# First modulation by quarters with joint u and q pieces, an fp32 gather, and expert 6's second down piece loaded early

## The chip, the cores and the metric

One core of a Trainium2 chip runs the whole program. The metric is device time in microseconds: three timed runs of the kernel before, and one profiled execution whose trace is read here. The engines are TensorE (PE; PEld is its weight load), VectorE (DVE), ScalarE (ACT), GpSimd (POOL) and SyncE (SP), which issues nearly all DMAs.

## The reference

One layer of a hybrid decoder block on 256 tokens of width 1024, in fp32. Cut to what matters:

```python
mod = silu(c) @ w_ada + b_ada                       # 6 x 1024 values
sh1, sc1, gt1, sh2, sc2, gt2 = split(mod, 6)
h = rms_norm(x, g_mix) * (1 + sc1) + sh1
u, q, k, v, ga, gb = split(h @ w_in, ...)           # 512, 512, 512, 512, 1024, 1024 columns
y_a = glu(gelu(s5(u)) @ w_glu)                      # state space branch
y_b = attention(rotary(q), rotary(k), v) @ w_attn_o # one causal block of 256 keys
x = x + gt1 * ((sigmoid(ga) * y_a + sigmoid(gb) * y_b) @ w_out)
h2 = rms_norm(x, g_ffn) * (1 + sc2) + sh2
top4, weights = softmax_top4(h2 @ w_router + b_router)   # of 32 experts
for e, rows in experts:                                  # rows gathered for expert e
    gate, up = split(h2[rows] @ w_gu[e] + b_gu[e])       # w_gu[e] 1024 x 2048
    act = (clip(up) + 1) * min(gate, 7) * sigmoid(1.702 * min(gate, 7))
    moe[rows] += weights * (act @ w_down[e] + b_down[e]) # w_down[e] 1024 x 1024
out = rms_norm(x + gt2 * moe, g_final)
```

## The kernel before

**Loads.** SP issues the weights in the order of the list `order` (lines 339 to 343), in pieces of 1 MB, into a ring of 12 slots (`ring`); a piece waits until the piece that held its slot twelve places earlier has been used (`wait_free`, line 405, on `w_used`, which counts in the order of `use_order`). The first eight pieces ("first") hold the columns of `w_ada` for shift 1 and scale 1, in an own layout; "in" pieces hold half of the rows of 512 columns of `w_in` (u is "in" 0 and 1, q is 2 and 3); then "ada", "ao", "glu", "out". The expert loop later uses the ring's slots 0 to 3 and 8 to 11 and two 4 MB stretches of the big tile `zone` for the gate-up weights (`gu_slots`, two buffers of 8 MB), and ring slots 4 to 7 for the down weights (two pieces of 2 MB). An expert's weights are 12 MB. SP's waits for the loop are the functions `next_gu`, `next_dn` and `next_fine_gu` (lines 485 to 498); each waits until the item that held the buffer has used it. Two rows of expert 4's second down piece (512 KB each) are loaded ahead of the loop, into `gate_mix` and `xn_tok`, after `x1` and `x_split` (lines 480 to 483).

**First modulation and u, q.** TensorE multiplies silu(c), spread over 32 columns, with the "first" pieces (`first_products`, line 573), in two halves of four pieces. Half 0 gives shift and scale for rows 0 to 511 of the model width, half 1 for the rest. For each half ScalarE copies the row out (`first_row_copy`), TensorE transposes it (`first_columns`), VectorE adds the bias and makes the scale (`first_modulation`), and VectorE and ScalarE write two blocks each of the modulated, transposed x (`hT`; `first_hidden`), from the transposes of `x_columns`. `proj(g, h)` (line 610) multiplies half h of the rows of column group g: u is group 0, q group 1, k group 2. The order on TensorE is written out (lines 599 to 608 and 734 to 744): products of half 0, u's first half, products of half 1 in between pieces of q's first half, then u's and q's second halves, then `proj(2, 0)`. Meanwhile VectorE and GpSimd build the state space's phase tables by doubling (`square`, `double`, `level`), with the state space's `coefficients` (line 1442) among it; lines 1476 to 1488 fix VectorE's order.

**Router and gather.** After the output projection, the tokens' normalized rows are split into three bf16 parts whose sum is the fp32 value (`xpart`, 1.5 MB of `zone` from column 16384): tokens 0 to 127 by lines 1275, 1277, 1706 and 1711, tokens 128 to 255 by lines 1294, 1299, 1740 and 1758. The gather for an expert multiplies each 128x128 block of tokens by features with a 0/1 matrix `pick` (128 tokens x 64 slots), so that `ps` bank 2 receives the expert's rows, transposed. For item 0 it is done in two halves: tokens 0 to 127 from the three parts (line 935), tokens 128 to 255 directly in fp32 (line 955). For every later item `gather` (line 968) runs all three parts of both halves.

**The loop.** An item is one expert with 64 slots; 32 experts are items 0 to 31. On TensorE an item (line 1038) is: bias rows (840), gate-up products in four pieces (1061), the previous item's combine (1029), `gather` for the next item, bias and position rows (1085, 1016), four transposes (1093), down products in two pieces (1108). VectorE and ScalarE work on the activation, the gathered rows' modulation and the sums beside it.

## Time and profile before

| | |
|---|---|
| median of 3 runs | 1164.39 us (1163.98 to 1164.95) |
| profiled execution, its own time | 1166.29 us |
| its span, first to last instruction | 1164.5 us |
| PE busy | 1126.0 us (97%) |
| DVE busy | 444.4 us (38%) |
| ACT busy | 136.3 us (12%) |
| POOL busy | 103.2 us (9%) |
| DMA | 459.40 MB, mean 395 GB/s |
| granted TensorE clock, mean | 0.996 |

Busy shares are averages over stages with different limits: a stage of loads and a modulation (to about 57 us), the mixers (to about 236 us), the router (to about 255 us) and the experts' loop, which takes three quarters of the span. An fp32 matmul of the program stands in the trace as two records, a bf16 one as one. Matmuls are pipelined, so the busy time of a group is less than its count times the mean of one.

### The profile page before, as it was taken

What the parts mean: (1) busy time and instruction counts of PE and PEld (TensorE: products, weight loads), DVE (VectorE), ACT (ScalarE), POOL (GpSimd) and SP (SyncE); (2) the same over time, 40 slices, a digit from 0 to 9 for tenths busy, and PEclk for the clock granted to TensorE, in tenths of its full rate; (3) what the DMA queues carried; (4) which work ended last, traced back from release to release, by engine and by line L of the source; (5) the groups of instructions that cost most, each with busy time, mean ns of one, the idle gap of its engine ahead of it and who ended that gap; (6) DMA issues with size and microseconds to landing.
All of it is one profiled execution on the core that took longest, in us unless ns stands there. A gap on an engine that the chain in (4) does not pass through costs nothing.

```text
span 1164.5 us, 16859 instructions
## 1 busy us (share of the span) xinstructions
PE 1126.0 (97%) x6852; PEld 490.1 (42%) x6852; DVE 444.4 (38%) x955; ACT 136.3 (12%) x296; POOL 103.2 (9%) x142
## 2 busy tenths in 40 slices
PE   8999999999999999999999999999999999999996
PEld 6547788544333333333333333333333333333332
DVE  6776758462232222333332223222222222222224
ACT  3113241141000000000000000000000000000002
POOL 6377730000000000000000000000000000000000
PEclk9999999999999999999999999999999999999998
DMA  9973379989999999999999999999999999999995
GB/s 374 389 287 109 109 287 390 419 321 423 426 428 425 429 429 431 431 430 430 431 430 432 430 432 431 429 427 432 431 431 430 432 432 431 431 431 422 428 424 214
DMA packets 41227, 459.40 MB, mean 395 GB/s; under 512 B 3716, under 2 KB 4232, under 8 KB 17896
## 3 DMA queue, kind: packets, MB, share of 16 engines
q1 hardware_dynamic: 40480, 458.09, 93.9%
q10 hardware_dynamic: 712, 0.81, 0.2%
q8 instruction: 26, 0.43, 0.1%
q14 instruction: 9, 0.07, 0.0%
HBM read 457.83 MB, written 1.05 MB: 394 GB/s over the span
## 4 chain that ended last, share of the span: by engine, by line
PE 77%; DMA 17%; DVE 3%; ACT 1%; issue 1%; SPq 1%; DVEq 0%
PE ps L1061 30%; PE ps L1108 16%; DMA ring<-in_w_gu 16%; PE ps L638 6%; PE ps L1029 4%; PE ps L973 3%; PE ps L635 3%; PE ps L822 2%; PE ps L1085 2%; PE ps L840 2%; PE ps L805 1%; PE ps L897 1%; DMA ring<-in_first 1%; PE ps L1093 1%; ACT tmp L1313 1%
## 5 line engine op out<-in xcount | busy, mean ns | idle before, releaser
L1061 PE MATMUL ps<-ring,zone 128*64 128x512 f32 x1024 | 227.0, 595 | 10.3 <-DMA ring<-in_w_gu 10.3
L1108 PE MATMUL ps<-ring,tmp 128*64 128x512 f32 x1016 | 225.1, 594 | 10.4 <-ACT tmp L1313 10.4
L1061 PE MATMUL ps<-zone 128*64 128x512 f32 x1024 | 227.2, 595 | 0.5 <-DMA zone<-in_w_gu 0.4
L1801 DVE TENSOR_TENSOR x_tok<-x_tok,ps 128x512 f32<-128x512 f32 x128 | 81.9, 682 | 260.6 <-PE ps L1029 259.3
L1061 PEld LDWEIGHTS ps<-ring,zone 128*64 128x64 f32 x1024 | 70.6, 137 | 162.5 <-issue 143.4
L1108 PEld LDWEIGHTS ps<-ring,tmp 128*64 128x64 f32 x1016 | 83.5, 137 | 131.3 <-issue 130.7
L1061 PEld LDWEIGHTS ps<-zone 128*64 128x64 f32 x1024 | 70.5, 137 | 153.5 <-issue 146.2
L1310 ACT ACTIVATE hT<-hT 128x256 f32<-128x256 f32 x64 | 24.0, 417 | 722.7 <-DVE hT L1816 722.7
L1816 DVE TENSOR_SCALAR hT<-ps 128x256 f32<-128x256 f32 x64 | 24.2, 420 | 190.7 <-PE ps L1061 190.7
L1795 DVE TENSOR_TENSOR tmp<-ps,zone 128x512 f32<-128x512 f32 x32 | 22.1, 692 | 162.5 <-PE ps L1108 162.5
L638 PE MATMUL ps<-hT,ring 128*128 128x256 f32 x320 | 73.9, 388 | 3.0 <-DVE hT L1468 1.9
L1029 PE MATMUL ps<-tmp,xn_tok 64*128 64x512 f32 x248 | 70.0, 641 | 0.0
L638 PEld LDWEIGHTS ps<-hT,ring 128*128 128x128 f32 x320 | 60.9, 194 | 13.5 <-issue 4.1
L973 PEld LDWEIGHTS ps<-ptmp,zone 128*128 128x128 bf16 x1488 | 45.1, 98 | 23.6 <-issue 23.6
L973 PE MATMUL ps<-ptmp,zone 128*128 128x64 bf16 x1488 | 48.8, 193 | 0.0
L635 PE MATMUL ps<-ring,hT 128*128 128x512 f32 x96 | 43.2, 598 | 0.0
L1029 PEld LDWEIGHTS ps<-tmp,xn_tok 64*128 64x128 f32 x248 | 18.7, 184 | 50.3 <-issue 50.3
L840 PE MATMUL ps<-cst,ptmp 32*64 32x512 f32 x256 | 34.8, 613 | 0.0
L1016 PE MATMUL ps<-cst,ptmp 32*64 32x512 f32 x128 | 34.4, 613 | 0.0
L1085 PE MATMUL ps<-cst,ptmp 32*64 32x512 f32 x128 | 34.4, 613 | 0.0
L1313 ACT COPY tmp<-ps 128x256 f32<-128x256 f32 x64 | 20.8, 375 | 86.3 <-PE ps L1093 86.3
L822 PE MATMUL ps<-zone,ring 128*128 128x256 f32 x128 | 28.2, 380 | 0.0
(328 smaller groups left out, 839.3 us busy)
## 6 DMA issues: line engine op xcount, KB each, us to landing
ring<-in_w_down SPq DMA_DIRECT2D x60, 2048.0 KB, 18.5
zone<-in_w_gu SPq DMA_DIRECT2D x23, 4096.0 KB, 27.6
ring<-in_w_gu SPq DMA_DIRECT2D x23, 4096.0 KB, 29.9
zone<-in_w_gu SPq DMA_DIRECT2D x14, 2048.0 KB, 13.4
ring<-in_w_gu SPq DMA_DIRECT2D x13, 2048.0 KB, 14.4
ring<-in_w_in SPq DMA_DIRECT2D x16, 1024.0 KB, 14.6
ring<-in_w_ada SPq DMA_DIRECT2D x16, 1024.0 KB, 12.4
ring<-in_w_gu SPq DMA_DIRECT2D x10, 1024.0 KB, 9.0
```

The costliest lines, as they stand in the source:

```text
L635: last = mm(ps[:, b + i, :], hT[:, k, P * i:P * i + P], w[:, kk, :], start=(k == 0), stop=(k == KD - 1))
L638: last = mm(ps[:, b + m // 2, (m % 2) * T:(m % 2) * T + T], w[:, kk, P * m:P * m + P], hT[:, k, :], start=(k == 0 and m % 2 == 0), stop=(k ...
L822: last = mm(ps[:, b + m // 2, (m % 2) * T:(m % 2) * T + T], w[:, kk, P * m:P * m + P], gluT[:, kk, :], start=(kk == 0 and m % 2 == 0), sto ...
L840: mm(ps[CAP * h:CAP * h + CAP, b, :], hotb[own, :], brow[own, 512 * h:512 * h + 512], start=True, stop=False, skip_group_check=True)
L973: last = mm(ps[:, 2, CAP * f:CAP * f + CAP], xpart[:, c, i, stored(f)], pick[:, i, :], start=(i == 0 and c == 0), stop=(i == TT - 1 and c ...
L1016: last = mm(ps[CAP * h:CAP * h + CAP, 5, :], hotb[3 * EXPERTS:P, :], brow[3 * EXPERTS:P, 0:2 * T], start=True, stop=True, skip_group_check ...
L1029: mm(ps[:, 6 + h, :], pickwT[half, P * t:P * t + P], ysb[half, :], start=True, stop=True).then_inc(S["comb_up"], 1)
L1061: last = mm(ps[CAP * h:CAP * h + CAP, b, :], hg[:, 2 * j + kk, :], w[:, kk, D * b + 512 * h:D * b + 512 * h + 512], start=False, stop=(j = ...
L1085: last = mm(ps[CAP * h:CAP * h + CAP, 3, :], hotb[own, :], brow[own, 512 * h:512 * h + 512], start=True, stop=False, skip_group_check=True)
L1108: last = mm(ps[CAP * h:CAP * h + CAP, 3, :], actT[:, q, j, :], row[:, 512 * h:512 * h + 512], start=False, stop=(j == DN_PIECES - 1 and q ...
L1313: nc.scalar.copy(actT[:, 2 * j:2 * j + 2].rearrange("p j h s -> p (j h s)"), ps[:, j, 0:T]).then_inc(S["actT_sb"], 1)
L1801: V.tensor_tensor(x_tok[:, t, 512 * h:512 * h + 512], x_tok[:, t, 512 * h:512 * h + 512], ps[:, bank + h, :], ALU.add).then_inc(S["comb_ad ...
```

## The change

Three things are changed together.

The first modulation goes by quarters of the model width. `first_layout` now packs two pieces a quarter; a new layout `pair_layout` packs u's and q's columns for two blocks of rows into one 1 MB piece ("uq" 0 to 3, in place of "in" 0 to 3). The load order is two "first" pieces, one "uq" piece, four times. On TensorE each quarter's products, transposes of x and transpose of the row stand among the u and q products of the quarter before (`pair`). VectorE's order is rearranged to match: `coefficients` comes after the first quarter, and `first_modulation` 1, 2, 3 stand between steps of the phase tables. Some early warm-up matmuls go (`WARM`'s later entries are not used any more).

The gather takes the normalized x in fp32 from `xn_tok` itself: two matmuls a block in place of six. `xpart`, its four splitting steps on VectorE and five on ScalarE, and their semaphores go; one ScalarE step writes the first half of `xn_tok` (line 1275 before). `pick` is fp32. Buffers that lay in `xn_tok` move: `pickwT` to `hT`, the weight rows to `ptmp`; the positions stay in `ps` bank 5, and TensorE's next positions wait for VectorE's use of them. The activation is written in place of `up`.

The zone that `xpart` held takes three of the four rows of expert 6's second down piece, `gate_mix` the fourth: 2 MB ahead of the loop instead of 1 MB for expert 4. Expert 6's piece is then skipped in the loop's loads (`fewer` shifts the count by one), and items 5 and 6 are written out on TensorE ahead of the hardware loop.

```diff
 def first_layout(w_ada):
-    w = w_ada[0, :, 0:2 * D].reshape(KD // 2, 2, P, 2, 2, RUN, P)
-    return np.ascontiguousarray(w.transpose(4, 0, 2, 1, 5, 3, 6).reshape(KD, P, SLOT))
+    w = w_ada[0, :, 0:2 * D].reshape(2, 4, P, 2, 4, T)
+    return np.ascontiguousarray(w.transpose(4, 0, 2, 1, 3, 5).reshape(KD, P, SLOT))
+
+def pair_layout(w_in):
+    w = w_in[0, :, 0:2 * W].reshape(4, 2, P, 2 * W)
+    return np.ascontiguousarray(w.transpose(0, 2, 1, 3).reshape(4, P, SLOT))
...
-    xpart = zone[:, 16384:19456].bitcast(BF16).rearrange("p (c i d) -> p c i d", c=3, i=TT)
+    early_rows = zone[:, 16384:20480].rearrange("p (q n) -> p q n", q=4)
...
-    order = several("first", 0, 1, 2, 3) + several("in", 0, 2) + several("first", 4, 5, 6, 7) + several("in", 1, *range(3, 15))
+    order = [("uq" if j == 2 else "first", q if j == 2 else 2 * q + j) for q in range(4) for j in (0, 1, 2)] + several("in", *range(4, 15))
...
-    EARLY = 4
+    EARLY = 6
...
             half_gu(1, 0, 0), half_gu(1, 0, 1), half_gu(1, 1, 1)
+            sp.dma_start(early_rows[:, 0:3], dn_rows(EARLY)[:, 1, 0:3]).then_inc(early_dn_in, 16)
             for j in range(4):
                 wait_free(PRE + 8 + j)
                 half_gu(1, 2 + j // 2, j % 2)
             half_gu(1, 1, 0)
             sp.wait_ge(S["x1"], 3)
-            sp.wait_ge(S["x_split"], 1)
-            for b in range(2):
-                sp.dma_start(early_rows[b], dn_rows(EARLY)[:, 1, 2 + b]).then_inc(early_dn_in, 16)
+            sp.dma_start(early_rows[:, 3], dn_rows(EARLY)[:, 1, 3]).then_inc(early_dn_in, 16)
...
-            proj(0, 0)
-            first_products(4)
-            for kk in range(3):
-                proj(1, 0, (kk,))
-                first_products(5 + kk)
-            proj(1, 0, (3,), (0, 1))
-            first_columns(1)
-            proj(1, 0, (3,), (2, 3))
-            proj(0, 1)
-            proj(1, 1)
+            for q in range(3):
+                pair(0, 2 * q)
+                pair(1, 2 * q)
+                first_products(2 * q + 2)
+                first_products(2 * q + 3)
+                x_columns(q + 1)
+                pair(0, 2 * q + 1)
+                first_columns(q + 1)
+                pair(1, 2 * q + 1)
+            pair(0, 6), pair(0, 7)
+            pair(1, 6), pair(1, 7)
             proj(2, 0)
...
             pe.wait_ge(S["pick_half"], 1)
-            pe.wait_ge(S["x_split"], 1)
+            pe.wait_ge(S["xh_set"], 1)
             for f in range(KD):
-                for c in range(3):
-                    mm(ps[:, 2 + f // 4, CAP * (f % 4):CAP * (f % 4) + CAP], xpart[:, c, 0, stored(f)], pick[:, 0, :],
-                       start=(f % 4 == 0 and c == 0), stop=False, skip_group_check=True)
+                mm(ps[:, 2 + f // 4, CAP * (f % 4):CAP * (f % 4) + CAP], xn_tok[:, 0, stored(f)], pick[:, 0, :],
+                   start=(f % 4 == 0), stop=False, skip_group_check=True)
...
                 for f in range(KD):
                     for i in range(TT):
-                        for c in range(3):
-                            last = mm(ps[:, 2, CAP * f:CAP * f + CAP], xpart[:, c, i, stored(f)], pick[:, i, :],
-                                      start=(i == 0 and c == 0), stop=(i == TT - 1 and c == 2), skip_group_check=True)
+                        last = mm(ps[:, 2, CAP * f:CAP * f + CAP], xn_tok[:, i, stored(f)], pick[:, i, :],
+                                  start=(i == 0), stop=(i == TT - 1), skip_group_check=True)
...
-                    pe.wait_ge(S["pw_sb"], i)
+                    pe.wait_ge(S["pwT_set"], i)
...
-                item(2 * q + 1, 1, q + 1, odd=q * 16 + 32)
-                item(2 * q + 2, 0, q + 2, odd=q * 16 + 48, early=(2 * q + 2 == EARLY))
-            with pe.Fori(FINE // 2, COARSE // 2) as q:
+                item(2 * q + 1, 1, q + 1, odd=q * 16 + 32, fewer=False)
+                item(2 * q + 2, 0, q + 2, odd=q * 16 + 48, fewer=False)
+            item(FINE, 1, EARLY // 2, fewer=False)
+            item(EARLY, 0, EARLY // 2 + 1, fewer=False)
+            with pe.Fori(EARLY // 2, COARSE // 2) as q:
...
             level(4)
-            square(V, link, 8, LOW)
             first_modulation(0)
-            double(V, link, 8, LOW, (tmp[:, 0], tmp[:, 1]))
-            level(16)
+            coefficients()
+            level(8)
+            square(V, link, 16, LOW)
+            first_modulation(1)
+            double(V, link, 16, LOW, scratch)
             level(32)
-            coefficients()
             square(V, link, T // 4, LOW)
-            first_modulation(1)
-            double(V, link, T // 4, LOW, (tmp[:, 0], tmp[:, 1]))
+            first_modulation(2)
+            double(V, link, T // 4, LOW, scratch)
+            square(V, link, T // 2, LOW)
+            first_modulation(3)
```

## Rows read from the trace of the kernel before

**Rows 1.** The page: what the DMAs moved, in 40 equal slices of 29.1 us.
```profile
GB/s 374 389 287 109 109 287 390 419 321 423 426 428 425 429 429 431 431 430 430 431 430 432 430 432 431 429 427 432 431 431 430 432 432 431 431 431 422 428 424 214
```

**Rows 2.** The chain that ended last, in order of time: start us, us, what.
```profile
300.73 1.51 PE ps L973 x48
...
328.44 1.51 PE ps L973 x48
...
875.93 7.09 PE ps L1061 x32
...
895.97 38.35 DMA ring<-in_w_gu
934.37 7.09 PE ps L1061 x32
```

**Rows 3.** TensorE's waits: who for whom, us in total, times, longest.
```profile
PE ps L1061 <- DMA ring<-in_w_gu: 10.3, 8, 1.5
...
PE ps L638 <- DVE hT L1468: 1.9, 1, 1.9
...
PE ps L1061 <- DMA zone<-in_w_gu: 0.4, 1, 0.4
```

**Rows 4.** Busy us by stretch: length, PE, PEld, DVE, ACT, POOL, PEclk, DMA, GB/s.
```profile
311.20:338.90 27.70, 27.37 (x174) 9.94 (x172) 8.23 (x19) 1.88 (x5) 0.00 (x0) 1.00 1.00 427
...
896.00:954.00 58.00, 54.44 (x345) 19.74 (x341) 16.45 (x38) 3.77 (x10) 0.00 (x0) 1.00 1.00 431
```

**Rows 5.** Timeline of TensorE, gathers: start us, us, engine, line, operands, [idle before].
```profile
252.76 1.97 PE L955 MATMUL ps<-ptmp,xn_tok 128*128 128x64 f32 x16
...
300.67 1.57 PE L973 MATMUL ps<-ptmp,zone 128*128 128x64 bf16 x48
```

**Rows 6.** Lines 973 and 955 by themselves: duration of one record, ns min/median/max.
```profile
L973 PE MATMUL ps<-ptmp,zone x1488: 193/193/203, 270.5 to 1116.2; 128*128 128x64 bf16 x186
...
L955 PE MATMUL ps<-ptmp,xn_tok x16: 275/275/294, 252.8 to 254.5; 128*128 128x64 f32 x16
```

**Rows 7.** Timeline of TensorE: two other runs of short fp32 matmuls.
```profile
15.27 1.09 PE L595 MATMUL ps<-head,xn_tok 128*128 128x128 f32 x8
...
280.95 1.53 PE L792 MATMUL ps<-head,mod 128*64 128x128 f32 x16
```

**Rows 8.** Timeline of the router stage, TensorE and VectorE.
```profile
243.80 1.88 PE L924 MATMUL ps<-ring,zone 128*128 128x512 f32 x4
245.87 0.86 PE L935 MATMUL ps<-ptmp,zone 128*128 128x64 bf16 x24 [0.19 <-DVE zone L1711]
...
245.72 0.69 DVE L1653 TENSOR_TENSOR xn_tok<-ps,zone 128x512 f32<-128x512 f32 x1
...
252.36 0.26 DVE L1719 TENSOR_SCALAR ptmp<-cst,posI 128x64 f32<-128x64 f32 x1
```

**Rows 9.** Timeline of the first stage, TensorE and VectorE.
```profile
11.78 1.07 PE L580 MATMUL ps<-ring,condb 128*32 128x256 f32 x16
...
14.53 0.18 DVE L318 TENSOR_TENSOR zone<-tmp 128x24 f32<-128x24 f32 x1
...
19.44 1.00 DVE L1468 TENSOR_SCALAR hT<-ps,scale,mod 128x256 f32<-128x256 f32 x2 [0.20 <-DVE scale L1463]
20.27 7.17 PE L638 MATMUL ps<-hT,ring 128*128 128x256 f32 x32 [1.07 <-DMA ring<-in_w_in]
...
31.90 0.18 DVE L1444 TENSOR_TENSOR zone<-sprm 128x16 f32<-128x16 f32 x1
...
37.92 0.18 DVE L1454 TENSOR_TENSOR sprm<-zone 128x16 f32<-128x16 f32 x1
...
41.26 8.83 PE L638 MATMUL ps<-hT,ring 128*128 128x256 f32 x32 [1.93 <-DVE hT L1468]
...
56.79 7.03 PE L635 MATMUL ps<-ring,hT 128*128 128x512 f32 x16
```

**Rows 10.** Busy us by stretch, as in the earlier table: just after TensorE's longest wait.
```profile
43.00:45.00 2.00, 2.00 (x6) 1.65 (x5) 1.93 (x3) 0.00 (x0) 0.00 (x0) 0.50 1.06 389
```

More of the change, by code:

```diff
@@ L235, in build @@
     late = hT.rearrange("p k t -> p (k t)")
-    gate, up, sig, act_ = (late[:, 512 * j:512 * j + 512] for j in range(4))
+    gate, up, sig = (late[:, 512 * j:512 * j + 512] for j in range(3))
+    pickwT, weight_rows = late[:, 6 * T:7 * T], ptmp[:, T:2 * T]
     squares = tmp.rearrange("p r n -> p (r n)")
@@ L573, in first_products @@
             def first_products(a):
-                half = a // 4
-                w = slot(take("first", a), 2 * RUN)
-                for kk in range(2):
-                    k = 2 * (a % 4) + kk
-                    for j in range(RUN):
-                        last = mm(ps[32 * j:32 * j + 32, 5 + half, 0:2 * P], condb[:, k, :], w[:, RUN * kk + j, :],
+                quarter, k4 = a // 2, a % 2
+                if quarter > 1 and k4 == 0:
+                    pe.wait_ge(S["mod1_sb"], quarter - 1)
@@ new lines, in pair @@
+            def pair(g, k):
+                w = slot(take("uq", k // 2), 2)
+                pe.wait_ge(S["hA_sb" if k % 2 else "hD_sb"], k // 2 + 1)
+                b = PROJ_BANK[g]
+                if g == 0:
+                    for m in range(4):
+                        last = mm(ps[:, b + m // 2, (m % 2) * T:(m % 2) * T + T], w[:, k % 2, P * m:P * m + P], hT[:, k, :],
+                                  start=(k == 0 and m % 2 == 0), stop=(k == KD - 1), skip_group_check=True)
+                    if k == KD - 1:
+                        last.then_inc(S["u_up"], 1)
+                else:
+                    for i in range(TT):
+                        last = mm(ps[:, b + i, :], hT[:, k, P * i:P * i + P], w[:, k % 2, W:2 * W], start=(k == 0), stop=(k == KD - 1))
+                    if k % 2 == 1:
+                        last.then_inc(w_used, 1)
@@ L1101, in item @@
                             pe.wait_ge(last_dn_in, 16)
-                        if early and j == DN_PIECES - 1 and q == 2:
-                            pe.wait_ge(early_dn_in, 32)
-                        row = early_rows[q - 2] if early and j == DN_PIECES - 1 and q >= 2 else w[:, q]
                         if j == 0 and q % 2 == 0:
```

215 lines of the change are left out of this document (99 added, 116 removed).

## The prediction

> **What bounds the kernel now.** I read the DMA rate by slices first, because the experts' weights are 32 times 12 MB. From about 262 us to the last slice but one the rate stands at 422 to 432 GB/s with no gap; between 87 and 146 us it is 109 [rows 1]. The experts' loop is then read in the chain of work that ended last. From item 1's gather to item 2's gather are 328.44 - 300.73 = 27.71 us, with nothing but TensorE pieces between them. Later the same chain holds one long DMA piece in every two items, and two items take 934.37 - 875.93 = 58.44 us, 29.22 each [rows 2]. So the loop starts bound by TensorE at 27.7 us an item, uses up the lead that the buffers had, and ends bound by the DMA at 29.2. TensorE's waits price the second part: 10.3 + 0.4 = 10.7 us in all for the experts' weights [rows 3]. The busy table agrees: in an item of the first kind TensorE works 27.37 of 27.70 us with the DMA at 427 GB/s, in a later stretch 54.44 of 58.00 us with the DMA at 431 [rows 4]. The two limits lie 1.5 us an item apart. TensorE work added to an item is free up to that, beyond it the whole loop is paced by TensorE.
>
> **The gather, in every item.** Before, 8 x 2 x 3 bf16 matmuls, 48 records; after, 8 x 2 fp32 matmuls. The old kernel already runs half of the new gather: line 955 multiplies the same kind of block (128x128 fp32 of xn_tok as weights, 64 moving columns) 8 times, which are 16 records. They took 1.97 us, the bf16 gather's 48 took 1.57 [rows 5]. One record lasts 275 ns there and 193 ns here [rows 6], so the distance from record to record is (1.97 - 0.275)/15 = 0.113 us in fp32 and (1.57 - 0.193)/47 = 0.0293 in bf16. The new gather is 32 x 0.113 = 3.62 us, the old one 48 x 0.0293 = 1.41: **+2.21 us an item**. Other fp32 rows with 128-column weights bound it: eight transposes of line 595 give (1.09 - 0.27)/7 = 0.117; the cheaper neighbour, line 792's sixteen with weights of only 64 columns, gives (1.53 - 0.28)/15 = 0.083 [rows 7]. I take 0.113, the row with the same operands. For the range I use 0.107 to 0.120, since the 64-column row is of another shape; that is 2.0 to 2.4 us.
>
> What the rows show is that a record with bf16 weights passes in a quarter of the time of one with fp32 weights, with the same 64 moving columns. The Trainium skill speaks against the change here: "TensorE: Matmul & The Clock Gate", section "Weight-path perf modes", says that the fast weight load is off for fp32; its section "LDWEIGHTS" gives columns/1.2 ns, an estimate of 107 ns for 128 columns against the 113 measured. By that the gather would be 3.42 us and the forecast some 6 us lower, still on the slower side.
>
> The new period is 27.70 + 2.21 = 29.91 us, above the DMA's 29.22. So TensorE paces all items, and the 10.7 us of weight waits go. Nothing hides the addition: the gather stands between the gate-up products and the down products, on the engine that is the limit. Behind it are the bias rows, the positions and the transposes; VectorE's activation is ready by then, so no wait there gets shorter that the rows show. Items 0 to 30 gather for the next one, 31 gathers: 31 x 2.21 = **+68.5**, less 10.7.
>
> **Item 0's own gather.** Its first half (line 935) was 24 bf16 records in 0.86 us and waited 0.19 for VectorE's third part; it becomes 16 fp32 records, 1.97 as line 955. VectorE and ScalarE no longer split x into three parts, but that was cover, not path: the last output matmul ends at 243.80 + 1.88 = 245.68 and VectorE's next addition starts at 245.72 either way. What follows on TensorE (router, transposes of the second half) starts later by 1.97 - 0.86 - 0.19 = 0.9, and through the top-4 selection so does the choice at 252.36 that line 955 waits for [rows 5, 8]. **+0.9**, between 0 (if the fill matmuls absorb it) and 1.5.
>
> **The first modulation by quarters.** Before, the third projection starts at 56.79. After, TensorE waits for two loaded pieces instead of four: the second is multiplied by 11.78 + 1.07 = 12.85. VectorE then is the later one: its fourth phase level ends at 14.71, and the modulation's three steps (0.17, 0.16, half of 1.00) give the first column block of h at about 15.6. From there the order is continuous work: u is 64 records at (7.17 - 0.39)/31 = 0.219, 14.0; q is 32 records at 7.03/16 = 0.44, 14.1; six products of modulation pieces at 1.07 (half the columns, twice the records; I take 1.15), 6.9; three sets of four transposes at half of 1.09, 1.6; three single ones at 0.2, 0.6. Sum 37.2: the third projection starts at 52.8 [rows 7, 9]. **-4.0**. The later work of all engines hangs on TensorE there (its only waits in the first stage are those of [rows 3] and one for a piece), so I let it all move along. Each quarter adds a chain: copy of the row, transpose, modulation. The q product of the earlier block (1.7 us) lies over it. VectorE has the coefficients before the second quarter: eleven steps that took from 31.90 to 38.10 before, beside GpSimd's long phase steps [rows 9]. If they take that again, the second quarter is about 2 us late. And in the old kernel a wait of 1.9 us was followed by a granted clock of 0.50, that is 1.2 of 2.4 GHz; 32 records that elsewhere take 7.17 took 8.83 [rows 3, 9, 10]. The new wait before the first block is as long. Both together leave nothing of the gain. Bounds: -5 to 0.
>
> **The loads.** Expert 4's two early rows (1 MB) become expert 6's four (2 MB), three in the zone that the split held, one in gate_mix. Three are queued on SP ahead of expert 1's last four half pieces, which wait for output slots anyway; the fourth, behind the wait for x1, no longer waits for the split. The swap of items 5 and 6 costs nothing that I see: each expert's pieces keep their buffer. One MB less in the loop is 1.05 MB / 431 GB/s = 2.4 us of DMA time, **worth nothing while TensorE paces the loop**. The new wait of the positions (for VectorE's weights instead of ScalarE's copy) is for work done at the start of the item; queued behind it are the down products, some 15 us later.
>
> **Sum** on the profiled execution: span 1164.5 + 68.5 - 10.7 + 0.9 - 4.0 = 1219.2, with the 1.8 us around the span 1221.0 against its own 1166.3. The median of the runs is 1164.4, 1.9 lower, so I give 1219.1.
>
> **Rivals.** *The DMA stays the limit* and the new kernel is faster. It decides at a gather of 1.41 + 1.52 = 2.93 us, 0.092 per record; below that the extra work lies under the DMA's 29.22 us, and the end moves by the early part and the moved MB: 1164.4 - 4.0 + 0.9 - 2.4 = 1159. For it: the 0.083 of line 792, and that only sixteen records of the exact shape exist. Against: those sixteen stood in a stretch with nothing else waiting, at 0.113. 5%.
> *A half hidden gather*: records at 0.095 to 0.105 give +1.6 to +1.95 each, 1200 to 1211. 6%.
> *The clock falls in the gather*: its array work is thinner than the rest of the item. A fall like that in [rows 10] cost 8.83 - 7.17 = 1.7 us; once in each of 31 items that is +53, 1272. Against: line 955 and the thin router stretch showed no lower clock. 4%.
> *The first stage gains nothing* (clock and VectorE as above) belongs to the forecast's own range: 1223.
>
> **How the numbers follow.** Forecast 85%, of which the first stage and the record distance spread: 2.0 an item gives 1212.6, with -5 in the first stage 1211.6; 2.4 gives 1225, with 0 in the first stage 1229. Range 1206 to 1229, which takes in part of the half hidden case. About 0.2% (2.3 us) is what a measurement of this kernel can tell from no change. Faster 0.05, same 0.01, slower 0.94.
>
> **What would show it.** The gather's group: 32 records in about 3.7 us. Items 29.9 us apart from first to last, TensorE's waits for experts' weights gone, the DMA rate in the loop at some 421 GB/s (12.58 MB / 29.9 us) instead of 431. The third projection starting near 53 us. If the items stand 29.2 apart and the weight waits remain, the gather was mis-sized and the first rival holds; if line 1061 after a gather takes over 7.1 us per 32 records, the clock did it.

## The result, and the profile after

The changed kernel takes 1226.26 us (median of 4 runs, 1222.78 to 1227.82) against 1164.44 for the kernel before on the same chip: a ratio of 1.0517, 95% interval 1.0494 to 1.054 (the two medians alone give 1.0531). The forecast was 1219 with a range of 1206 to 1229. The profiled execution took 1227.2 us, its span is 1225.3; before 1164.5, so 60.8 us were added.

| step | forecast, us | in the profiles, us |
|---|---|---|
| 31 gathers | +68.5 | +68.5 (items 29.91 apart, 27.70 before) |
| waits for experts' weights | -10.7 | -10.7 (none left) |
| item 0's own gather | +0.9 | +0.7 |
| first stage | -4.0 (-5 to 0) | +3.2 |
| sum | +54.7 | +61.7, of 60.8 measured |

The loop first: the timeline of TensorE in the kernel after (start us, us, engine, line, operands, records, and in brackets the idle time before), two gathers in a row with the down products behind the first.

```profile
306.73 3.79 PE L988 MATMUL ps<-ptmp,xn_tok 128*128 128x64 f32 x32
...
312.45 7.09 PE L1122 MATMUL ps<-ring,tmp 128*64 128x512 f32 x32 [0.34 <-ACT tmp L1325]
...
336.64 3.79 PE L988 MATMUL ps<-ptmp,xn_tok 128*128 128x64 f32 x32
```

The gather is 32 records in 3.79 us, (3.79 - 0.275)/31 = 0.1134 from record to record, where 0.113 was read from line 955 [rows 5, 6]. From gather to gather are 336.64 - 306.73 = 29.91 us. The down products behind it take 7.09 as before: the clock stays up. The busy table by stretch (length, PE, PEld, DVE, ACT, POOL, granted clock, DMA share, GB/s), one period and two late ones:

```profile
317.00:347.00 30.00, 29.66 (x158) 12.15 (x156) 8.49 (x19) 1.67 (x5) 0.00 (x0) 1.00 1.00 416
896.00:956.00 60.00, 59.33 (x314) 24.46 (x316) 16.99 (x38) 3.34 (x10) 0.00 (x0) 1.00 1.00 421
```

Both kinds of stretch of [rows 4] have become one: TensorE is busy 29.66 of 30 and 59.33 of 60 us, and the late stretch moves 421 GB/s instead of 431. TensorE's waits (who for whom, us in total, times, longest) say the same against [rows 3]:

```profile
PE ps L1122 <- ACT tmp L1325: 10.7, 32, 0.3
PE ps L615 <- DVE hT L1477: 6.5, 2, 4.1
```

No wait for an expert's weights is left. The first line is TensorE's wait for ScalarE ahead of the down products, which the kernel before has as well (10.4 us in 31 times). New is the second line: 6.5 us in two waits for VectorE's `hT`, where before there was one of 1.9. They stand in the first stage. TensorE's timeline there, against [rows 9]:

```profile
15.81 3.62 PE L615 MATMUL ps<-hT,ring 128*128 128x256 f32 x8 [2.35 <-DVE hT L1477]
...
40.78 3.75 PE L615 MATMUL ps<-hT,ring 128*128 128x256 f32 x8 [4.14 <-DVE hT L1477]
...
60.03 7.03 PE L651 MATMUL ps<-ring,hT 128*128 128x512 f32 x16
```

and the granted clock in the same places (columns as in the table above), with the stretch between them for comparison:

```profile
17.00:19.00 2.00, 2.00 (x7) 1.55 (x6) 1.73 (x9) 0.00 (x0) 1.61 (x6) 0.50 0.99 414
21.00:23.00 2.00, 2.00 (x66) 1.73 (x65) 1.42 (x6) 0.00 (x0) 1.69 (x5) 1.00 0.99 414
41.00:43.00 2.00, 2.00 (x5) 1.60 (x6) 1.90 (x4) 0.00 (x0) 0.00 (x0) 0.50 1.05 388
```

Both times TensorE waits, 2.35 and 4.14 us, it goes on at a granted clock of 0.50, 1.2 of 2.4 GHz: eight records of u take 3.62 and 3.75 us where the undisturbed quarters take 1.89. The third projection (line 651) starts at 60.03 instead of 56.79 before. In the router stage, item 0's two gathers:

```profile
248.74 1.89 PE L951 MATMUL ps<-ptmp,xn_tok 128*128 128x64 f32 x16
...
256.67 1.97 PE L971 MATMUL ps<-ptmp,xn_tok 128*128 128x64 f32 x16
```

The second starts 3.91 us later than in [rows 5], 3.2 of which it brings along from the first stage.

What delays the second wait is read on VectorE: the six steps of its doubling for 32 phases, first and last, between the modulation ahead of it and the one that it holds up.

```profile
25.95 0.54 DVE L1477 TENSOR_SCALAR hT<-ps,scale,mod 128x256 f32<-128x256 f32 x1
...
30.98 1.30 DVE L317 TENSOR_TENSOR tmp<-zone 128x248 f32<-128x248 f32 x1
...
37.23 1.34 DVE L322 TENSOR_TENSOR zone<-tmp 128x248 f32<-128x248 f32 x1
...
40.09 0.55 DVE L1477 TENSOR_SCALAR hT<-ps,scale,mod 128x256 f32<-128x256 f32 x1
```

GpSimd runs its own doubling of 504 elements a step in the same microseconds:

```profile
30.96 1.05 POOL L317 TENSOR_TENSOR zone<-zone 128x504 f32<-128x504 f32 x1
...
37.00 1.30 POOL L322 TENSOR_TENSOR zone<-zone 128x504 f32<-128x504 f32 x1
```

Each VectorE step of 248 elements takes 1.14 to 1.35 us, about as long as the GpSimd step beside it (1.05 to 1.30). The experiments show what they take when they come first.

### The profile page after: what moved, and what is told of

The parts are those of the page before. It is cut to its first block, busy times and chain, and to the rows that moved or that the text cites. A ratio compares the mean times of both kernels' runs of the same rounds, so it can differ in the third digit from the quotient of the medians.

```text
span 1225.3 us, 16083 instructions
## 1 busy us (share of the span) xinstructions
PE 1194.8 (98%) x6466; PEld 564.0 (46%) x6466; DVE 447.5 (37%) x955; ACT 127.0 (10%) x295; POOL 102.4 (8%) x142
## 3 DMA queue, kind: packets, MB, share of 16 engines
HBM read 457.83 MB, written 1.05 MB: 375 GB/s over the span
## 4 chain that ended last, share of the span: by engine, by line
PE 95%; DVE 2%; ACT 1%; issue 1%; DMA 0%; SPq 0%; DVEq 0%
PE ps L1076 37%; PE ps L1122 19%; PE ps L988 9%; PE ps L1044 5%; PE ps L654 5%; PE ps L857 3%; PE ps L1098 3%; PE ps L839 2%; PE ps L651 2%; PE ps L941 1%; PE ps L615 1%; PE ps L822 1%; PE ps L914 1%; PE ps L1106 1%; ACT tmp L1325 1%; PE ps L621 1%
## 5 line engine op out<-in xcount | busy, mean ns | idle before, releaser
L1122 PE MATMUL ps<-ring,tmp 128*64 128x512 f32 x1008 | 223.4, 594 | 10.7 <-ACT tmp L1325 10.7
L988 PEld LDWEIGHTS ps<-ptmp,xn_tok 128*128 128x128 f32 x992 | 113.1, 192 | 23.6 <-issue 23.6
L988 PE MATMUL ps<-ptmp,xn_tok 128*128 128x64 f32 x992 | 117.3, 276 | 0.0
L1044 PE MATMUL ps<-tmp,hT 64*128 64x512 f32 x248 | 70.0, 641 | 0.0
L654 PE MATMUL ps<-hT,ring 128*128 128x256 f32 x256 | 57.9, 382 | 0.0
L654 PEld LDWEIGHTS ps<-hT,ring 128*128 128x128 f32 x256 | 47.7, 190 | 7.4 <-issue 1.4
L1044 PEld LDWEIGHTS ps<-tmp,hT 64*128 64x128 f32 x248 | 18.7, 184 | 50.3 <-issue 50.3
L651 PE MATMUL ps<-ring,hT 128*128 128x512 f32 x64 | 28.2, 594 | 0.0
```

Source lines behind the costliest of these rows:

```text
L651: last = mm(ps[:, b + i, :], hT[:, k, P * i:P * i + P], w[:, kk, :], start=(k == 0), stop=(k == KD - 1))
L654: last = mm(ps[:, b + m // 2, (m % 2) * T:(m % 2) * T + T], w[:, kk, P * m:P * m + P], hT[:, k, :], start=(k == 0 and m % 2 == 0), stop=(k ...
L988: last = mm(ps[:, 2, CAP * f:CAP * f + CAP], xn_tok[:, i, stored(f)], pick[:, i, :], start=(i == 0), stop=(i == TT - 1), skip_group_check= ...
L1044: mm(ps[:, 6 + h, :], pickwT[half, P * t:P * t + P], ysb[half, :], start=True, stop=True).then_inc(S["comb_up"], 1)
L1122: last = mm(ps[CAP * h:CAP * h + CAP, 3, :], actT[:, q, j, :], w[:, q, 512 * h:512 * h + 512], start=False, stop=(j == DN_PIECES - 1 and q ...
```

## The experiments

Each kernel was timed beside the kernel before on the same chip, whose medians were 1163.9 to 1165.4.

**One part at a time.** The first two take the change apart. The edit of the first: `first_layout`, `pair_layout`, the load order, TensorE's and VectorE's order of the first stage as in the change, everything else as before.

```diff
-            proj(0, 0)
-            first_products(4)
...
+            for q in range(3):
+                pair(0, 2 * q)
+                pair(1, 2 * q)
+                first_products(2 * q + 2)
...
```

> The kernel before with the first modulation by quarters and the joint u and q pieces; gather in bf16 and expert 4's early rows as before. Theory A: the first stage itself costs 3.4 us (in the changed kernel the third projection starts at 60.19 instead of 56.79, because TensorE waits 4.1 us for VectorE's second quarter and runs at the lower clock after two waits), and the whole chain behind it, the DMA's included, moves along: 1164.4 + 3.4 = 1167.8 us, third projection at 60.2. Rival B, the loop's buffers take up a late start, because the end is set by the DMA: 1164.4 us within 0.5. Rival C, the stage gains 4 us as forecast when the gather is not there: 1160.4.

Measured 1167.82 us (12 runs, 1164.23 to 1169.35), ratio 1.002 (1.0009 to 1.0031). The quarters do not gain the 4.0 us; on the median they lose 2, and that median is theory A's. But the runs fall in two groups: four are below 1166 us, with a mean granted clock of 0.996 or 0.997, and eight above 1167, with 0.993 to 0.995. The profiled execution, 1165.07, is of the first group. TensorE's timeline in it:

```profile
15.34 1.97 PE L619 MATMUL ps<-hT,ring 128*128 128x256 f32 x8 [2.34 <-DVE hT L1490]
...
37.54 3.58 PE L619 MATMUL ps<-hT,ring 128*128 128x256 f32 x8 [2.93 <-DVE hT L1490]
...
55.59 7.03 PE L655 MATMUL ps<-ring,hT 128*128 128x512 f32 x16
```

After the first wait, as long as in the kernel after (2.34 us), the clock did not fall this time: 1.97 us instead of 3.62. The second wait is 2.93 instead of 4.14, and the third projection starts at 55.59 instead of 60.03 (theory A had 60.2). Of the second group this kernel has no profile.

The second is the complement: the gather, its buffers and the loads as in the change, the first stage as before.

```diff
-                        for c in range(3):
-                            last = mm(ps[:, 2, CAP * f:CAP * f + CAP], xpart[:, c, i, stored(f)], pick[:, i, :],
...
+                        last = mm(ps[:, 2, CAP * f:CAP * f + CAP], xn_tok[:, i, stored(f)], pick[:, i, :],
...
-    EARLY = 4
+    EARLY = 6
```

> The changed kernel with the first stage of the kernel before: fp32 gather and expert 6's early piece alone. Theory A: items 29.91 us apart as in the changed kernel, third projection back at 56.8, total 1226.3 - 3.4 = 1222.9 us. Rival B, the miss of 7 us lies in the loop and not in the first stage: 1226 us, and items further apart than 29.91.

Measured 1221.21 (1221.02 to 1222.79), ratio 1.0484 (1.0467 to 1.0502). Items are 330.98 - 301.07 = 29.91 apart again. The gather alone is the whole loss of the loop, and the first stage's part of the change costs some 5 us on top: 1226.26 - 1221.21.

Theory A was 1.7 us too high, and had the third projection at 56.8. TensorE's timeline, at the place of the longest wait in [rows 9]:

```profile
40.61 7.14 PE L634 MATMUL ps<-hT,ring 128*128 128x256 f32 x32 [1.38 <-DVE hT L1455]
47.59 13.90 PE L631 MATMUL ps<-ring,hT 128*128 128x512 f32 x32
```

This is the first stage of the kernel before, but the wait is 1.38 us instead of 1.93 and the clock did not fall behind it: 7.14 us instead of 8.83. The third projection is the second half of the last line, so it starts near 54.5 and not at 56.79. The one execution that the forecast was read from had a fall of the clock that this one has not; it was also 1.9 us above its median.

**How much gather does the DMA hide?** My first rival put the break-even at a gather of 2.93 us. Two kernels shorten the gather. The first leaves out two of the eight feature blocks:

```diff
-                for f in range(KD):
+                for f in range(6):
```

> The changed kernel, whose gather leaves out two of the eight feature blocks: 12 of 16 fp32 matmuls, 24 records at 0.113 = 2.71 us, so 1.30 more than the bf16 gather and an item of 29.0 us, less than the DMA's 29.22. Theory A, the sum of TensorE's work decides as long as it exceeds what the DMA needs in all: the kernel before without its 10.7 us of weight waits is 1153.7, plus 3.4 and 0.5 before the loop, plus 31 x 1.30 = 1197.9 us. Rival B, the forecast's own break-even (a gather below 2.93 us lies under the DMA's 29.22): the DMA sets the end, 1164.4 + 3.9 - 2.4 for the moved MB = 1165.9 us.

Measured 1198.2 (1197.85 to 1201.36), ratio 1.0292. The second leaves out tokens 128 to 255, so that 16 records are left:

```diff
-                    for i in range(TT):
-                        last = mm(ps[:, 2, CAP * f:CAP * f + CAP], xn_tok[:, i, stored(f)], pick[:, i, :],
-                                  start=(i == 0), stop=(i == TT - 1), skip_group_check=True)
+                    last = mm(ps[:, 2, CAP * f:CAP * f + CAP], xn_tok[:, 0, stored(f)], pick[:, 0, :],
+                              start=True, stop=True, skip_group_check=True)
```

> The changed kernel, whose gather leaves out tokens 128 to 255: 8 of 16 fp32 matmuls, 16 records, 1.81 us, 0.40 more than the bf16 gather, items of 28.1 us. Theory A (sum of TensorE's work): 1153.7 + 3.9 + 31 x 0.40 = 1170.0 us, with hardly a wait for experts' weights. Rival B (the DMA sets the end as soon as an item of TensorE is shorter than 29.22): 1165.9 us with some 4 us of such waits. Rival C, the fp32 gather is not what costs the time: still above 1200.

Measured 1171.49 (1168.3 to 1174.92), ratio 1.0064 (1.0042 to 1.0085). Two gathers in a row of the kernel without two feature blocks, on TensorE's timeline:

```profile
304.47 2.89 PE L988 MATMUL ps<-ptmp,xn_tok 128*128 128x64 f32 x24
...
333.49 2.89 PE L988 MATMUL ps<-ptmp,xn_tok 128*128 128x64 f32 x24
```

and one of the kernel without tokens 128 to 255:

```profile
300.48 2.00 PE L987 MATMUL ps<-ptmp,xn_tok 128*128 128x64 f32 x16
```

At 2.89 us, just under the break-even, the rival wanted 1165.9; the time is 32 us above that, though the items are 333.49 - 304.47 = 29.02 apart, closer than the DMA's 29.22. Theory A holds in both: the loop costs TensorE's sum of work, because the DMA starts with a lead and its 29.22 us an item do not count until that is used up. What the DMA hides is no more than the 10.7 us of waits in all, 0.35 us an item; that puts the break-even at 1.41 + 0.35 = 1.76 us, an estimate, as no run has a gather of that length.

**What sets 0.113 us a record?** The next kernel halves the moving columns; slots 32 to 63 are left out.

```diff
-                        last = mm(ps[:, 2, CAP * f:CAP * f + CAP], xn_tok[:, i, stored(f)], pick[:, i, :],
+                        last = mm(ps[:, 2, CAP * f:CAP * f + 32], xn_tok[:, i, stored(f)], pick[:, i, 0:32],
```

> The kernel after, with 32 instead of 64 moving columns in each record of the gather; slots 32 to 63 of every expert are left out. Theory A, the record is paced by its fp32 weights (128x128): 0.113 us from record to record as with 64 columns, the gather 3.7 to 3.8 us, items 29.8 to 29.9 us apart, about 1224 us. Theory B, it is paced by the moving columns: half, 0.06 us from record to record, the gather 2.1 us, items some 28.2 apart, the weight waits back, about 1175 us.

Measured 1289.43 (one run). On the record theory A holds, on the time neither. TensorE's timeline of this kernel, two gathers and the down products behind the first:

```profile
309.29 4.49 PE L988 MATMUL ps<-ptmp,xn_tok 128*128 128x32 f32 x32
...
316.87 8.09 PE L1122 MATMUL ps<-ring,tmp 128*64 128x512 f32 x32
...
342.06 3.76 PE L988 MATMUL ps<-ptmp,xn_tok 128*128 128x32 f32 x32
```

and its busy table by stretch (columns as above), just behind the first of these gathers and in the gate-up products later:

```profile
313.80:317.00 3.20, 3.07 (x14) 1.09 (x16) 1.52 (x3) 0.59 (x2) 0.00 (x0) 0.50 1.02 428
325.00:333.00 8.00, 8.00 (x42) 2.38 (x42) 0.69 (x1) 0.00 (x0) 0.00 (x0) 1.00 1.00 430
```

The gather at 342.06 takes 3.76 us with half the columns, so the moving columns do not set the 0.113; the runs below vary the weights. But the gather before took 4.49, and the down products behind it 8.09 instead of 7.09: the granted clock stands at 0.50 in the 3.2 us behind that gather and is back at 1.00 eight us later, where the kernel after has 1.00 throughout the same place. The down products are slow behind all 31 gathers: 30 whole groups take 8.09 to 9.45 us, and the one that reads half of its weights from `zone` takes 5.24 for its first 16 records instead of 3.65. In the list of TensorE's groups (busy us, mean ns, idle before), where the kernel after has 223.4:

```profile
L1122 PE MATMUL ps<-ring,tmp 128*64 128x512 f32 x1008 | 275.9, 708 | 6.3 <-ACT tmp L1325 3.7
```

This is my rival of the falling clock, at work in another kernel than the one that was predicted: 1289.4 - 1226.3 = 63 us, of which 52.5 are in this group, near the 53 that I gave it.

The same block with bf16 weights: only the upper halves of the fp32 words are multiplied, the lower 16 bits of x are left out.

```diff
-                        last = mm(ps[:, 2, CAP * f:CAP * f + CAP], xn_tok[:, i, stored(f)], pick[:, i, :],
+                        own = slice(2 * stored(f).start + 1, 2 * stored(f).stop, 2)
+                        last = mm(ps[:, 2, CAP * f:CAP * f + CAP], xn_tok[:, i, :].bitcast(BF16)[:, own],
+                                  pick[:, i, :].bitcast(BF16)[:, 1:2 * CAP:2],
```

> The kernel after, with the gather made of bf16 matmuls on the upper halves of the same fp32 words: the lower 16 bits of x are left out. 16 records with the same 128x128 block, bank and order. Theory A, only the fp32 weights are slow: 0.029 us from record to record, the gather 16 x 0.029 + 0.16 = 0.6 us, about 3.2 us an item less than with fp32; items start some 26.7 us apart, the DMA then paces the loop, weight waits of 20 us or more, about 1160 to 1168 us. Theory B, the place in the bank or the stride of the operands costs: records at 0.06 or more, the gather over 1.1 us.

Measured 1169.87 (one run). A gather of this kernel, on TensorE's timeline:

```profile
305.86 0.65 PE L989 MATMUL ps<-ptmp,xn_tok 128*128 128x64 bf16 x16
```

and TensorE's waits for weights in it:

```profile
PE ps L1078 <- DMA ring<-in_w_gu: 14.2, 11, 1.6
PE ps L1124 <- DMA ring<-in_w_down: 11.6, 11, 1.2
PE ps L1078 <- DMA zone<-in_w_gu: 7.2, 10, 1.0
```

(0.65 - 0.193)/15 = 0.030 us a record: theory A, the element type and not the place or the stride. (The moving 0/1 columns are bf16 here too, but the run above shows that the moving columns do not set the pace.) With so little work TensorE waits 33 us for weights, and this kernel shows the floor that the DMA gives with the changed loads: some 11 us above the 1159 of my first rival. 6.9 us of that are the first stage (the third projection starts at 59.70, where that sum had 52.8). The loop is 2.5: from its first gather to the end it takes 1168.1 - 273.99 = 894.1 us, against 1164.5 - 270.49 = 894.0 before, so the moved 1 MB that the rival priced at 2.4 us brought nothing here. And 1.9 is the difference of the two starting points: the rival counted from the median, while 56.79 and 894.0 are from the profiled execution. Item 0's gather gave 0.3 back.

**Can fp32 weights be made cheap?** Each 128x128 block is loaded as two of 64 columns, for the two halves of the output in turn; nothing is left out.

```diff
-                        last = mm(ps[:, 2, CAP * f:CAP * f + CAP], xn_tok[:, i, stored(f)], pick[:, i, :],
...
+                        for h in range(2):
+                            own = slice(stored(f).start + CAP * h, stored(f).start + CAP * h + CAP)
+                            last = mm(ps[CAP * h:CAP * h + CAP, 2, CAP * f:CAP * f + CAP], xn_tok[:, i, own], pick[:, i, :],
```

> The kernel after, with each fp32 weight block of the gather loaded as two of 64 columns, 64 records instead of 32. Theory A, a record is paced by the columns of its weights and a row of the trace with 64 columns and 64 moving (0.031 to 0.036 us a record) holds here: the gather 2.0 to 2.5 us, 0.6 to 0.9 an item above the bf16 gather, 1153.7 + 3.9 + 31 x (0.6 to 0.9) = 1176 to 1186 us. Theory B, halving the columns only halves the time of a record: 64 x 0.057 = 3.6 us, as with 128 columns, 1224 to 1227 us. Theory C, as the 0.083 us of the nearest 64-column row of the kernel before: 64 x 0.083 = 5.3 us, 1275 us.

Measured 1173.15 (1172.79 to 1173.86), ratio 1.008 (1.0063 to 1.0096), just below theory A's range. To tell whether it is the small block or the order, another kernel takes the same 64 records with all of the lower half first:

```diff
-                for f in range(KD):
-                    for i in range(TT):
-                        for h in range(2):
+                for h in range(2):
+                    for f in range(KD):
+                        for i in range(TT):
```

> The kernel after with the same 64 weight blocks of 64 columns in the gather as the run before, but all 32 of the lower half of the output first and then all 32 of the upper half, where that run took the halves in turn (2.09 us a gather, 0.030 a record). Theory A, it is the alternation of the two halves that hides one record's weights under the other's columns: about 0.06 us a record, the gather 3.7 to 3.9 us, items 29.9 apart, 1224 to 1228 us. Theory B, blocks of 64 columns are fast by themselves: 2.1 us, 28.2 apart, about 1173 us.

Measured 1226.29 (one run): theory A. A gather with the halves in turn, on TensorE's timeline:

```profile
303.03 2.09 PE L990 MATMUL ps<-ptmp,xn_tok 128*64 128x64 f32 x64
```

and one with the halves apart:

```profile
306.52 3.77 PE L990 MATMUL ps<-ptmp,xn_tok 128*64 128x64 f32 x64
```

The same records: (2.09 - 0.222)/63 = 0.030 in turn, (3.77 - 0.222)/63 = 0.056 apart. A record of 64 fp32 columns costs half of one of 128, and half of that again if its neighbour goes to the other half of the output. The Trainium skill's page "TensorEngine Tiling (Array Packing)", section "Key Properties", says that different tiles can load weights and multiply in parallel; the two runs agree. The orders differ in a second thing: in turn, two matmuls in a row share their moving columns. At 128 weight columns such sharing gains nothing (the kernel without tokens 128 to 255 shares them throughout, at (2.00 - 0.276)/15 = 0.115 a record); at 64 it was not tried by itself.

The first of these two expectations leaned on a row with 64 weight columns. The one that the kernel before has at that pace is the router's; it has 32 moving columns and not 64, and its code (line 854) takes the two halves in turn as well:

```profile
236.47 1.12 PE L854 MATMUL ps<-ptmp,hT 128*64 128x32 f32 x32
```

That is (1.12 - 0.223)/31 = 0.029 us a record, so the cheap order could be read from the trace before the change was made.

**The first stage.** Undo VectorE's lateness: the third quarter's modulation is put between two steps of the doubling for 32 (`double` calls it after the third of its six).

```diff
-            level(32)
+            square(V, link, 32, LOW)
+            double(V, link, 32, LOW, scratch, lambda: first_modulation(2))
             square(V, link, T // 4, LOW)
-            first_modulation(2)
```

> The kernel after, with the third quarter's modulation placed between two steps of VectorE's doubling for 32 instead of behind all of them. Theory A, the doubling beside GpSimd makes that quarter late, and the late quarter makes the clock fall: the wait of 2.9 to 4.6 us before the third pair goes, or shrinks below 1 us, no fall of the granted clock between 39 and 47 us, the third projection starts at 53 to 56 us instead of 55.6 to 60.2, the time 1219 to 1223 us. Theory B, the first wait and its clock fall at 15 to 21 us carry the loss: the third projection stays at 58 or later and the time at 1224 to 1228.

Measured 1220.22 (1219.82 to 1220.5), 6.0 us below the kernel after; theory A. TensorE's timeline of this kernel in the first stage:

```profile
15.57 1.97 PE L617 MATMUL ps<-hT,ring 128*128 128x256 f32 x8 [2.37 <-DVE hT L1479]
...
45.85 3.69 PE L617 MATMUL ps<-hT,ring 128*128 128x256 f32 x16 [1.62 <-DVE hT L1479]
...
52.82 7.03 PE L653 MATMUL ps<-ring,hT 128*128 128x512 f32 x16
```

and VectorE's, the last step of the doubling for 32 ahead of the moved modulation, and that modulation:

```profile
30.66 0.42 DVE L319 TENSOR_TENSOR zone<-tmp 128x248 f32<-128x248 f32 x1
...
33.54 0.55 DVE L1479 TENSOR_SCALAR hT<-ps,scale,mod 128x256 f32<-128x256 f32 x1
```

The third projection starts at 52.82, which is the 52.8 of the forecast, though a wait of 1.62 us is left before the last quarter. The steps of the doubling that ran ahead of GpSimd's took 0.42 us each. The clock did not fall after the first wait in this execution (1.97 us), so it is not separated here. The next kernel should do that: eighteen matmuls without use fill the first wait, nothing else is changed.

```diff
             first_columns(0)
+            for _ in range(18):
+                mm(ps[:, 6, T:T + P], ident, ident, start=True, stop=True, skip_group_check=True)
```

> The kernel after with eighteen matmuls without use in TensorE's first wait (2.35 us), and nothing else changed. Theory A, part of the first stage's loss is the clock after that wait: the first pair takes 1.9 us instead of 3.62, everything behind it starts 1.7 us earlier, VectorE's second quarter too, so the third projection starts at 58.3 to 58.5 us instead of 60.2 and the time is 1224 to 1225 us; the second wait of 4 us stays. Theory B, VectorE's doublings alone set the third quarter: the second wait grows by the 1.7 us, third projection and time as in the kernel after, 60.2 and 1226 us.

Measured 1226.7 (1226.02 to 1229.17), ratio 1.0529 (1.0512 to 1.0547), the time of theory B, but not for its reason. TensorE's timeline, with the eighteen matmuls at line 631:

```profile
12.98 4.18 PE L631 MATMUL ps<-head 128*128 128x128 f32 x36
17.00 1.89 PE L615 MATMUL ps<-hT,ring 128*128 128x256 f32 x8
...
40.83 3.75 PE L615 MATMUL ps<-hT,ring 128*128 128x256 f32 x8 [4.60 <-DVE hT L1479]
```

and VectorE's, its second modulation and the first step of the doubling for 32:

```profile
25.83 0.54 DVE L1479 TENSOR_SCALAR hT<-ps,scale,mod 128x256 f32<-128x256 f32 x1
...
31.01 1.31 DVE L317 TENSOR_TENSOR tmp<-zone 128x248 f32<-128x248 f32 x1
```

The 36 records took 4.18 us, more than the 2.35 of the wait that they were to fill, and the first pair starts at 17.00 instead of 15.81. The clock was kept (1.89), the lateness was not removed: VectorE's second modulation comes at 25.83 as in the kernel after (25.95), and everything behind it is the same. So this run does not show that keeping the clock gains anything; it shows that a late first pair is enough for the rest, with or without a low clock. The chain in these two kernels is then: the first pair ends late (clock or other work); the transpose for quarter 1 and with it VectorE's second modulation come 2 us later (25.95 against 23.94 below); its doubling for 32 then begins together with GpSimd's long steps. The kernel with 16 records a gather has the early case, on VectorE's timeline:

```profile
23.94 0.54 DVE L1476 TENSOR_SCALAR hT<-ps,scale,mod 128x256 f32<-128x256 f32 x1
...
29.58 0.42 DVE L317 TENSOR_TENSOR tmp<-zone 128x248 f32<-128x248 f32 x1
...
31.84 0.42 DVE L322 TENSOR_TENSOR zone<-tmp 128x248 f32<-128x248 f32 x1
...
36.83 0.54 DVE L1476 TENSOR_SCALAR hT<-ps,scale,mod 128x256 f32<-128x256 f32 x1
```

Six steps of 0.42 us against six of 1.14 to 1.35 beside GpSimd: 4.9 us more, of which 40.09 - 36.83 = 3.3 reach the modulation, since in the early case the small steps behind the doubling stand beside GpSimd's long ones instead, and four of them take 0.88 to 1.10 us. On its page "SBUF — State Buffer", section "Who interferes with whom", the Trainium skill says that a VectorE instruction with two SBUF inputs contends with a GpSimd instruction that reads SBUF. The steps' lengths agree.

An early first pair does not settle it alone. In the kernel with the halves in turn it was early too (its first eight records took 1.97 us, VectorE's second modulation came at 24.00), but GpSimd's long steps began at 31.28 instead of 31.94, and two of VectorE's six steps and four small ones fell beside them. VectorE's third modulation and TensorE's second wait there:

```profile
38.73 0.55 DVE L1479 TENSOR_SCALAR hT<-ps,scale,mod 128x256 f32<-128x256 f32 x1
...
39.42 3.75 PE L615 MATMUL ps<-hT,ring 128*128 128x256 f32 x8 [4.73 <-DVE hT L1479]
```

So how much the wait costs depends on where the steps of the two engines fall, and a shift of less than 1 us moved the modulation by 1.9.

**Both repairs.** The kernel before with the quarters, and the modulations of quarters 0, 2 and 3 placed between steps of the doublings, after the second, third and fourth; eight matmuls without use in the first wait. The order and the eight matmuls were not tried apart. The edit, against the kernel with the quarters alone:

```diff
-            level(4)
-            first_modulation(0)
+            square(V, link, 4, LOW)
+            double(V, link, 4, LOW, (tmp[:, 0], tmp[:, 1]), lambda: first_modulation(0), 2)
...
+            double(V, link, 32, LOW, scratch, lambda: first_modulation(2), 3)
             square(V, link, T // 4, LOW)
...
+            double(V, link, T // 4, LOW, scratch, lambda: first_modulation(3), 4)
```

> The kernel before with the stage by quarters alone, and VectorE's modulation of quarters 0, 2 and 3 put between two steps of the doublings for 4, 32 and 64; eight more matmuls without use fill TensorE's first wait. Theory A, the stage by quarters lost its gain to VectorE's doublings and to the clock after the waits, and the whole end moves with the third projection: the first wait 1.2 us instead of 2.35 and mostly filled, the second and the third near 0, no clock fall before 60 us, the third projection at 50 to 52 us instead of 56.79 before, the time 1164.4 - (4.8 to 6.8) = 1158 to 1160 us. Theory B, the DMA sets the end of the loop however early it starts: third projection as in A, the time 1163 to 1165 us and weight waits of 15 us instead of 10.7.

Measured 1160.61 (1159.63 to 1161.24), ratio 0.9966 (0.9952 to 0.9979): 0.3% faster than the kernel before, and faster than the kernel after. It lies just above theory A's range and well below B's. Its third projection on TensorE's timeline:

```profile
50.85 7.03 PE L663 MATMUL ps<-ring,hT 128*128 128x512 f32 x16
```

and TensorE's waits for weights:

```profile
PE ps L1090 <- DMA ring<-in_w_gu: 10.9, 8, 1.5
```

No wait for VectorE is left in the first stage, and the third projection starts at 50.85, 5.9 us earlier than before. The median gains 3.45 us, the profiled execution 6.0 in its span (1158.5 against 1164.5, of an execution that was 1.9 above its median); against the 54.5 of the first stage without a fall of the clock, 50.85 is 3.6 us earlier, which is the median's gain. The weight waits stay at 10.9: the loads move forward with TensorE, as I had let them in the forecast.

The last kernel joins all of it with the split gather of 64 columns on the changed kernel.

```diff
+                        for h in range(2):
+                            own = slice(stored(f).start + CAP * h, stored(f).start + CAP * h + CAP)
...
+            double(V, link, 32, LOW, scratch, lambda: first_modulation(2), 3)
             square(V, link, T // 4, LOW)
...
+            double(V, link, T // 4, LOW, scratch, lambda: first_modulation(3), 4)
```

> The kernel after with both repairs: the gather in weight blocks of 64 columns, the halves in turn, and the modulation of quarters 0, 2 and 3 placed between the steps of the doublings. Theory A, both parts add up: TensorE's sum of 1153.7 + 31 x 0.52 + 0.5 = 1170.3 less the 4.8 to 6.8 us of the first stage, 1163.5 to 1165.5 us, no weight waits of note. Theory B, the DMA with its 2 MB less in the loop is the limit: above that, 1166 to 1168 us, with weight waits of 3 us or more.

Measured 1165.56 (1165.23 to 1167.22), ratio 1.0011 (1.0002 to 1.002), at the upper end of theory A's range, without weight waits. That is 7.6 us below the split gather alone, which the first stage gives. With both repairs the change stays within 0.2% of the kernel before; against the run above, fp32 gather and early loads still cost 1165.56 - 1160.61 = 5.0 us.

## Why the prediction was right, and where it was not

**The gather: right.** 0.113 us a record, read from sixteen records of the same shape in the kernel before, became 0.1134 in 992. The cheaper neighbour, 0.083 of line 792, was rightly not taken; it has 64-column weights, and the runs show that there both width and order matter.

**Who paces the loop: right.** Items 29.91 us apart from the second to the last, the waits for weights gone, 421 GB/s: these signs that the forecast named are there. The third projection near 53 is not.

**The first rival's break-even: wrong.** I compared one item's two limits, 29.22 and 27.70, and allowed a free 1.52 us for all items. But my own first paragraph has the loop start with a lead, and the waits of all items together were 10.7 us; 10.7/31 = 0.35 is what could be hidden. Gathers of 2.89 and 2.00 us gave 1198.2 and 1171.5, on the line of TensorE's sum. It did not touch the forecast, since both break-evens lie below 3.62, but the 5% for that rival were too many.

**The first stage: wrong.** This is the mis-sized term: -4.0 with bounds of -5 and 0, measured +3.2 in the profile and +5 between the medians with and without the quarters. The two differ because the profiled execution before had a fall of the clock; so the forecast seems to have counted that fall twice, once in the 4.0 (from 56.79, where 54.5 would have left 1.7) and once in the 1.9 down to the median. I had named the two causes, the clock after the first wait and VectorE, and had bounded them by a gain of nothing. Both came. The step that failed is VectorE's: I looked for the delay in the coefficients ahead of quarter 2, but those took 2.5 us (15.58 to 18.13) and cost nothing. The delay was in the doublings ahead of the third quarter, which I had not counted at all; the two-microsecond slip of the first pair moved them beside GpSimd's long steps, and the second wait brought a second fall of the clock. With VectorE's order mended the third projection started at 52.82, which is my 52.8 by luck: a wait of 1.62 us is in it, and TensorE's work took 52.82 - 15.57 - 1.62 = 35.6 us where my sum had 37.2 (the six products of modulation pieces took 5.9 instead of 6.9).

That the time is still in the range is luck as well. The stage lies outside its own bounds; the room came from the range's other half, which allowed 2.4 us an item for a gather that took 2.21.

**Item 0's own gather: right**, 0.7 for 0.9. **The loads: right** in that the 1 MB moved out of the loop brought nothing with TensorE as the limit. The run with bf16 halves adds that it brought nothing with the DMA as the limit either, where I had 2.4 us.

**The falling clock in the gather.** At 64 columns it did not come, in any of 31 items. At 32 columns it came in all 31. So the rival named a real mechanism, which the changed kernel does not meet.

What is still open: why the clock falls after the first wait in some executions and not in others, with waits of 2.29 to 2.37 us all the same.

## What to carry to other kernels

Where a loop begins bound by one engine and ends bound by another, the slack for added work is the total of the late waits (here 10.7 us over 31 items), not the difference of the two periods (1.5 us in each). An order of work that fits between two engines' steps can lose more from a slip than the slip itself; put the step that another engine waits for between the long steps, not behind them. Before splitting fp32 into bf16 parts for speed, price the fp32 version with 64-column weights that go to the two halves of the output in turn: here 2.09 us, against 3.79 with 128 columns and 1.57 for the three bf16 parts.

## What the runs showed of the hardware

- A matmul record with 64 fp32 weight columns and 64 moving columns passes in 0.030 us when neighbours go to different halves of the output, in 0.056 when they go to the same half; with 128 weight columns in 0.113, with 64 or with 32 moving columns alike.
- Less work in each record made the kernel slower: with 32 moving columns in the gather the granted clock fell to 0.50 behind a gather, and the down products behind all 31 were slower, up to 9.45 us instead of 7.09.
- After the same wait of 2.3 us TensorE went on at 0.50 in some executions and at full clock in others; the eight records behind it took 1.97 to 3.62 us.
- A VectorE step of 248 elements (two inputs) took 0.42 us beside GpSimd's steps of 8 elements and 1.14 to 1.35 beside those of 504.
